# The SSM input product with its weights stationary, frames streamed 512 at a time, and channels shuffled by DMA

**Profiler page.** One profiled execution on the slowest core, in us unless ns is written; L12 is line 12 of the kernel. 1 busy time (PEld: TensorE's weight loads), 2 busy tenths in 40 slices (PEclk: granted clock), 3 DMA queues, 4 the chain that ended last, 5 costly groups with the idle time before them and its releaser, 6 DMA issues.

```text
span 615.5 us, 8950 instructions; the slowest of 8 cores (598.4 to 615.5 us)
## 1 busy us (share of the span) xinstructions
PE 509.4 (83%) x3481; PEld 425.5 (69%) x3483; DVE 327.1 (53%) x653; ACT 213.4 (35%) x397; POOL 277.0 (45%) x193
## 2 busy tenths in 40 slices
PE   2599966995859499929778999995979999999991
PEld 0276635884758388818666858674857999999890
DVE  6599899812584773716914186352243335234413
ACT  2451422722122161510234365142434343343520
POOL 4152422322425219574660111043844867888750
PEclk9999877785858678967979997697987999999996
DMA  7986727385850127354047733145752665445202
GB/s 226 286 286 183 176 35 212 62 182 119 219 136 18 53 49 237 111 171 140 34 163 194 257 105 103 68 135 208 268 178 94 233 242 185 138 171 172 69 1 91
DMA packets 39454, 92.48 MB, mean 150 GB/s; under 512 B 11172, under 2 KB 18116, under 8 KB 39268
## 3 DMA queue, kind: packets, MB, share of 16 engines
q1 hardware_dynamic: 31152, 81.15, 41.6%
q10 hardware_dynamic: 8260, 10.75, 7.7%
HBM read 81.65 MB, written 5.98 MB: 142 GB/s over the span
## 4 chain that ended last, share of the span: by engine, by line
PE 59%; DVE 18%; DMA 8%; POOL 5%; issue 4%; ACT 2%; SPq 1%; ACTq 1%; POOLq 0%; DVEq 0%
PE banks L506 14%; PE banks L507 13%; PE banks L508 13%; DVE ssm L1613 4%; PE banks L490 3%; PE banks L829 3%; DMA ssm_scratch<-kvr 3%; DMA raw<-in_ada 2%; PE banks L688 2%; DMA u_rows<-in_cols 2%; PE banks L603 2%; PE banks L561 1%; DVE ssm L1592 1%; PE banks L575 1%; PE banks L801 1%
## 5 line engine op out<-in xcount | busy, mean ns | idle before, releaser
L1272 POOL TENSOR_TENSOR pair<-raw,pair 128x1024 fp32r<-128x1024 f32 x66 | 157.9, 2414 | 141.6 <-ACT pair L873 141.6
L506 PE MATMUL banks<-hh,pair 128*128 128x288 f32 (+3 forms) x496 | 156.5, 315 | 14.4 <-DVE hl L1677 7.5
L507 PE MATMUL banks<-hl,pair 128*128 128x288 f32 (+3 forms) x496 | 152.6, 308 | 0.0
L508 PE MATMUL banks<-hh,pair 128*128 128x288 f32 (+3 forms) x496 | 151.9, 306 | 0.0
L506 PEld LDWEIGHTS banks<-hh,pair 128*128 128x128 f32 x496 | 96.8, 195 | 29.8 <-issue 10.2
L507 PEld LDWEIGHTS banks<-hl,pair 128*128 128x128 f32 x496 | 97.3, 196 | 0.6
L508 PEld LDWEIGHTS banks<-hh,pair 128*128 128x128 f32 x496 | 96.9, 195 | 0.5
L873 ACT ACTIVATE pair<-raw 128x1024 fp32r<-128x1024 f32 x66 | 67.9, 1054 | 56.3 <-DMA raw<-in_dense 53.4
L490 PE MATMUL banks<-raw,vecs 128*2 128x512 f32 x192 | 31.5, 740 | 25.8 <-DMA raw<-in_ada 25.8
L506 PE MATMUL banks<-pair 128*128 128x512 f32 x56 | 26.4, 471 | 11.9 <-ACT frames_mem L915 8.4
L506 PE MATMUL banks<-pair,hh 128*128 128x512 f32 x80 | 36.2, 452 | 0.0
(11 more groups left out here) (269 smaller groups left out, 936.9 us busy)
## 6 DMA issues: line engine op xcount, KB each, us to landing
raw<-in_dense SPq DMA_DIRECT2D x66, 512.0 KB, 4.8
raw<-in_ada SPq DMA_DIRECT2D x48, 512.0 KB, 5.7
u_rows<-frames_mem ACTq DMA_DIRECT2D x16, 256.0 KB, 5.0
raw<-ssm_scratch SPq DMA_DIRECT2D x8, 512.0 KB, 6.5
raw<-in_cols SPq DMA_DIRECT2D x5, 512.0 KB, 14.0
u_rows<-in_cols SPq DMA_DIRECT2D x4, 512.0 KB, 12.9
late<-in_fold SPq DMA_DIRECT2D x4, 512.0 KB, 10.3
late<-in_cols SPq DMA_DIRECT2D x4, 512.0 KB, 7.2
```

What stands on the lines that cost most here:

```text
L506: pe.matmul(o, ah, bh, start=first_, stop=False)
L507: pe.matmul(o, ah, bl, start=False, stop=False)
L508: return pe.matmul(o, al, bh, start=False, stop=last_)
L1272: pool.tensor_tensor(lo, slot(("dense", n)), hi.bitcast(F32), ALU.subtract)\
```

**Timings so far.**

| | before |
|---|---|
| time, median of 3 | 623.46 us (617.76 to 624.75) |
| span of the profiled execution, slowest core | 615.5 us (cores 598.4 to 615.5) |
| TensorE busy | 509.4 us, 83% |
| VectorE busy | 327.1 us, 53% |
| ScalarE busy | 213.4 us, 35% |
| GpSimd busy | 277.0 us, 45% |
| DMA | 92.48 MB in 39,454 packets, mean 150 GB/s, 11,172 packets under 512 B |
| mean granted TensorE clock, slowest core | 0.853 |

**Computes.**

```python
# trunk(x, c, ...), layer 0 (even); layer 1 is a short convolution block
mod = c @ w_ada[layer] + b_ada[layer]
shift, scale, gate = jnp.split(mod[:, None, :], 3, axis=-1)
h = rms_norm(x, norm_g[layer]) * (1.0 + scale) + shift
z = h @ w_in_even[e]
q, k, v, g_a, u, g_s = jnp.split(z, EVEN_SPLITS, axis=-1)
...
o_s, hT_re, hT_im = ssm_branch(u, h0_re, h0_im, ...)
mixed = jnp.concatenate([o_a * jax.nn.silu(g_a), o_s * jax.nn.silu(g_s)], axis=-1)
x = x + gate * (mixed @ w_out_even[e])

def ssm_branch(u, h0_re, h0_im, ...):
    ug = uf.reshape(B, T, SSM_GROUPS, SSM_GROUP)          # 32 groups of 16 channels
    bu_re = jnp.einsum('gpc,btgc->btgp', bb_re, ug)       # 64 complex states for each group
    bu_im = jnp.einsum('gpc,btgc->btgp', bb_im, ug)
    ...
    _, _, hr, hi = lax.associative_scan(combine, elems, axis=1)
    y = jnp.einsum('gcp,btgp->btgc', c_re, hr) - jnp.einsum('gcp,btgp->btgc', c_im, hi)
    y = jax.nn.gelu(y.reshape(B, T, SSM_WIDTH) + d * uf)
    a, gl = jnp.split(y @ w_glu + b_glu, 2, axis=-1)
    return a * jax.nn.sigmoid(gl), hr[:, -1], hi[:, -1]
```

**Patch.** The weights of the SSM's input (`u0` to `u3`, unscaled) are split once and become the stationary operand. The frames are loaded with channels on the partitions, scaled by the adaptation's scale, split in a high part (ScalarE) and a low part (VectorE), and stream past 512 at a time, in four batches. The result has channels on the partitions; VectorE multiplies it by a row of inverse root mean squares that TensorE has broadcast, ScalarE adds a bias, and eight DMAs for each batch shuffle it into chunk order. TensorE's input turns and the bias row go. The last batch is normalised and shifted before it is split, stays in `hh` and `hl`, and is the input of the projections; their own load and normalisation go. The stores of `C` and of the Toeplitz rows and the order of loads on the queue change with it.

The core of the diff:

```diff
-NTILE = SEQ // P
 NB = 4
-TPB = NTILE // NB
-NC = TPB * P // L
+TOK = SEQ // NB
+NC = TOK // L
 NS = DEC // L
 NY = 1 + OWN // L + NS
 Y0 = NC - OWN // L - 1
+AT0 = TOK - PCOLS
+HCOLS = TOK + DEC + 2
+MID = (4, 5, 6)
+ALL = (4, 5, 6, 0, 1, 2, 3)
...
+    dense = lambda name: [("dense", INDEX[name])]
+    cols = lambda b: [("cols", 4 * b + i) for i in range(4)]
+    seq = dense("u0") + [("ada", i) for i in range(8)]
+    for i in range(4):
+        seq += [("cols", i)] + (dense(f"u{i + 1}") if i < 3 else [])
+    seq += cols(1) + [("ada", i) for i in range(8, 16)] + cols(2) + cols(3)
     ada = 16
-    for name in DENSE:
...
-        fold_w = late[:, 0:4 * SLOT].rearrange("p (i n) -> p i n", i=4)
-        xw = late[:, 0:KT * W].rearrange("p (k n) -> p k n", k=KT)
...
-        hh = sb("hh", [P, KT, W], F32R)
-        hl = sb("hl", [P, KT, W], F32R)
+        hh = sb("hh", [P, KT, HCOLS], F32R)
+        hl = sb("hl", [P, KT, HCOLS], F32R)
+        wh, wl = [y[:, :, AT0:AT0 + W] for y in (hh, hl)]
...
+            def store_c():
+
+                sp.wait_ge(E["c_set"], 1)
+                by_pair = c_store.rearrange("p (q g m) -> p q g m", g=2, m=P)
+                for r, src in enumerate((cpow, cpow_im)):
+                    for gg in range(2):
+                        sp.dma_start(by_pair[HD * r:HD * r + HD, :, gg, :],
+                                     src[HD * gg:HD * gg + HD, :, 1:, :].rearrange("p q j c -> p q (j c)"))\
+                            .then_inc(E["c_stored"], 16)
...
+            def move_frames(b):
+
+                sp.wait_ge(E["u_ready"], 8 * (b + 1))
+                if b:
+                    sp.wait_ge(*filled(f"x{b - 1}_i1"))
+                else:
+                    sp.wait_ge(E["c_stored"], 64)
+                    sp.wait_ge(*filled("tz3_1"))
+                for j in range(L):
+                    sp.dma_start(uT[CH * j:CH * j + CH, :, 0:NC],
+                                 uc[b][:, :, NC * j:NC * j + NC]).then_inc(E["u_moved"], 16)
...
+            def load_own():
+
+                for dst, src in ((kc, t_in["k_cache"]), (v_sb[:, 5, :], t_in["v_cache"]), (rope, t_in["rope"])):
+                    sp.dma_start(dst, src).then_inc(E["kv_loaded"], 16)
+                sp.wait_ge(E["part_lo"], 8 * NB)
+                sp.wait_ge(E["ada_turned"], 2)
+                sp.dma_start(x, t_in["x0"]).then_inc(E["x_loaded"], 16)
...
+                if (kind, i) == ("cols", 1):
+                    load_constants()
+                elif (kind, i) == ("cols", 11):
+                    clear_store()
+                elif (kind, i) == ("dense", INDEX["q2"]):
+                    store_c()
+                    move_frames(0)
+                    store_k()
+                    load_own()
+                    move_sample()
+                    move_frames(1)
+                elif (kind, i) == ("dense", INDEX["q3"]):
+                    move_frames(2)
+                elif (kind, i) == ("dense", INDEX["ga0"]):
+                    move_frames(3)
+                elif (kind, i) == ("dense", INDEX["ga3"]):
+                    load_masks()
 
             sp.wait_ge(E["y_ready"], KT)
...
-            def frames_tile(t):
-
-                o = take(pe, f"u{t}")
-                pe.wait_ge(E["x_split"], t + 1)
-                xh, xl = [kt8(p) for p in x_parts(t)]
-                for k in range(KT):
-                    if t == 0:
-                        pe.wait_ge(E["w_folded"], k + 1)
-                    wh, wl = [kt8(p, 2)[:, k % 2, :] for p in parts(k // 2)]
-                    mm = three(o, (xh[:, k, :], xl[:, k, :]), (wh, wl), k == 0, k == KT - 1)
-                mm.then_inc(fills(f"u{t}"), 1)
-
-            def mean_squares(g):
-
-                o = take(pe, f"ms{g}")
+            def frames(b, *ks):
+
+                for k in ks:
+                    if b == 0 and k % 2 == 0:
+                        pe.wait_ge(E["split"], k // 2 + 1)
+                    pe.wait_ge(E["part_lo"], 8 * b + k + 1)
+                    hi, lo = w_u(k)
+                    for a in range(4):
+                        o = take(pe, f"u{b}_{a}") if k == 0 else bank(f"u{b}_{a}")
+                        at = slice(P * a, P * a + P)
+                        mm = three(o, (hi[:, at], lo[:, at]), (hh[:, k, 0:TOK], hl[:, k, 0:TOK]), k == 0, k == KT - 1)
+                        if k == KT - 1:
+                            mm.then_inc(fills(f"u{b}_{a}"), 1)
+                    if k < KT - 1:
+                        mm.then_inc(E["k_used"], 1)
+
...
-            def bias_row():
-
-                pe.wait_ge(E["mod_set"], 2)
-                o = take(pe, "brow")
-                for k in range(KT):
-                    mm = pe.matmul(o, mods(0, 0, k, 0).to_broadcast([P, P]), kt8(fold_w[:, k // 2, :], 2)[:, k % 2, :],
-                                   start=(k == 0), stop=(k == KT - 1))
-                mm.then_inc(fills("brow"), 1)
...
+            def frame_rows(b):
+
+                o = take(pe, f"nb{b}")
+                pe.wait_ge(E["frame_diag"], b + 1)
+                pe.matmul(o, ones[:, :], frame_diag.rearrange("p t n -> p (t n)"), start=True, stop=True)\
+                    .then_inc(fills(f"nb{b}"), 1)
+                if b == 0:
+                    o = take(pe, "nbs")
+                    pe.matmul(o[:, 0:DEC], ones[0:DEC, :], sample_diag, start=True, stop=True)\
+                        .then_inc(fills("nbs"), 1)
+
+            def sample_inputs():
+
+                o = take(pe, "su")
+                pe.wait_ge(E["hs_lo"], 2)
+                for a in range(4):
+                    at = slice(P * a, P * a + P)
+                    for k in range(KT):
+                        hi, lo = w_u(k)
+                        mm = three(o[:, (DEC + 2) * a:(DEC + 2) * (a + 1)], (hi[:, at], lo[:, at]),
+                                   (hh[:, k, TOK:HCOLS], hl[:, k, TOK:HCOLS]), k == 0, k == KT - 1)
+                mm.then_inc(fills("su"), 1)
 
             def b_powers(n):
                 if n == 0:
-                    pe.wait_ge(E["const_loaded"], 16 * 4)
...
-            def turn_inputs(b):
-
-                at, by_group = NC * (b % 2), u_rows[:, :, :].rearrange("p j m -> p (j m)")
-                for i in range(NUT):
-                    pe.wait_ge(E[f"u_moved{i}"], 16 * TPB // NUT * (b + 1))
-                for a in range(4):
-                    o = take(pe, f"ut{b}_{a}")
-                    for i in range(8):
-                        mm = pe.transpose(o[:, i * NC:(i + 1) * NC], by_group[at:at + NC, 8 * a + i::GROUPS],
-                                          ident[at:at + NC, at:at + NC])
-                    mm.then_inc(fills(f"ut{b}_{a}"), 1)
-                if b == NB - 1:
...
-                            pe.wait_ge(E["u_turned"], 4 * b + 4)
+                            pe.wait_ge(E["u_moved"], 16 * L * (b + 1))
...
-            for t in range(3):
-                frames_tile(t)
-            ada_pair(4)
-            frames_tile(3)
-            ada_pair(5)
-            frames_tile(4)
-            ada_pair(6)
-            frames_tile(5)
-            mean_squares(0)
-            ada_pair(7)
-            frames_tile(6)
+            frames(0, *range(KT))
+            frame_squares(0)
+            b_powers(0)
+            b_powers(1)
+            frame_rows(0)
+            for n in range(2, 8):
+                b_powers(n)
+            for k in range(4):
+                frames(1, k)
+                ada_pair(4 + k)
+            frames(1, 4, 5)
             ada_turn(1)
-            bias_row()
-            mean_squares(1)
-            frames_tile(7)
-            for n in range(8):
-                b_powers(n)
+            frames(1, 6, 7)
+            frame_squares(1)
+            sample_inputs()
+            frame_rows(1)
+            frames(2, 0, 1)
+            frame_squares(2)
+            frames(2, 2)
+            frame_rows(2)
+            frames(2, 3)
+            frame_squares(3)
             for m in range(4):
                 toeplitz_rows(m)
-            frames_tile(8)
-            frames_tile(9)
-            mean_squares(2)
-            turn_inputs(0)
-            frames_tile(10)
+            frames(2, 4)
+            frame_rows(3)
+            frames(2, 5, 6, 7)
+            frames(3, 0, 1, 2)
             chunk_states(0)
-            frames_tile(11)
-            turn_inputs(1)
-            mean_squares(3)
-            frames_tile(12)
+            frames(3, 3, 4, 5, 6, 7)
             chunk_states(1)
-            frames_tile(13)
-            norm_sums(0)
-            norm_rows(0)
-            frames_tile(14)
-            frames_tile(15)
-            turn_inputs(2)
-            project("v", 0, W, ready=("h_lo", lambda k: 2 * k + 2))
+            project("v", 0, W)
             chunk_states(2)
-            for i in range(4):
-                sample_inputs(i)
             turn_values()
             project("k", 0, W)
             project("q0")
             ada_pair(8)
             project("q1")
```

(233 more changed lines are left out.)

667 lines of the change are left out of this document (275 added, 392 removed).

**Estimate beforehand.** The prediction took the first 290 us as bound by a chain of short handovers, no single engine. Some 32 us off TensorE's path and 15 us of handovers, less 10 us for shuffles, gave 623.5 - 37 = 586 us, range 564 to 614.

**Outcome.** Change in run time: +3.7%.

| | before | after |
|---|---|---|
| time, median of 4 | 620.61 us (615.6 to 624.75) | 637.53 us (636.6 to 640.35) |
| ratio to before | | 1.0367, 95% interval 1.0315 to 1.0419 |
| span of the profiled execution, slowest core | 615.5 us | 634.8 us (cores 625.7 to 634.8) |
| TensorE busy | 509.4 us | 500.1 us |
| VectorE busy | 327.1 us | 311.5 us |

The kernel became 3.7% slower, and every engine has less to do. So time was lost in waits, not in work added overall. The clock over the whole kernel is no cause: TensorE's mean granted clock on the slowest core was 0.853 before and 0.869 after.

The account below looks back on a forecast made before the run.

Parts of the forecast that it names:

- The step on TensorE's work: In the first 290 us, TensorE loses 39.8 us of turns, bias row and normalisation, gains 7.6 us of broadcasts: net some 32 us.
- The step on handovers: In the first 290 us, handovers per tile become handovers per batch, taken to save another 15 us.
- VectorE's work: Stays about equal: loses about 60 us, gains about 55 us, including 32 splits of 512 columns (24 us).
- The shuffles: 4,096 runs of 256 bytes per batch on the weights' queue; first hidden behind the frames, the other three charged 10 us.
- the strongest counter-case: All four shuffles paid in full, about 64 us before chunk states and weight loads, giving some 640 us.
- What follows is unchanged: After the third batch's chunk states, which should begin about 37 us earlier, the rest of the kernel keeps its time.

**Why the prediction was wrong.**

The forecast was 586 us, faster by 37. Measured were 637.5 us, slower: by 17 against the median of 620.6 us before, and by 23 by the ratio of 1.0367.

**The main cause.** Two costs of the new form lie on the path ahead of the scores. The first is the sample's small product, now with the weights stationary: with its operands' roles put back the kernel took 625.2 us in place of 637.5, so it makes 12.3 us of a loss of 23. The second is the sums of squares, which ScalarE and VectorE make by turns over one buffer while the batch's eviction waits: with them cut to an eighth the kernel took 621.5 us, 16.0 us less. With both edits it took 606.4 us, beside 614.2 us for the kernel before. The two figures are not of one kind. The first compares two forms of the same work. The second leaves out work that the kernel before did too, where TensorE waited 6.0 us for it; how much of the 16.0 us is loss against that kernel is not shown.

**The step on TensorE's work** listed what leaves (input turns, bias row, the projections' own normalisation, 39.8 us) and what comes (four row broadcasts, 7.6 us), net 32 us. What it left out is the sample's product. That went from 24 matmuls of 512 columns in 6.6 us to 96 of 34 columns in 17.6 us, 11 us in the trace and 12.3 us in the time. The rest of the list is borne out: of its terms 26.5 us were busy time and 13.3 us waits, 26.5 less 7.6 and less the 11 are 7.9 us, and TensorE's busy time fell by 9.3 us. Few moving columns do not make a matmul cheap when each has a new stationary tile: at full clock the pitch was 111 ns for 34 columns, and 231 ns for 512. The Trainium skill, "TensorE: Matmul & The Clock Gate", section "LDWEIGHTS (loading the stationary operand)", prices a load by its columns, about P / 1.2 ns, which as an estimate is 107 ns for 128; the 111 ns agree. The Trainium skill, "TensorEngine Tiling (Array Packing)", section "When to Use Tiling", proposes to swap the operands, together with column tiling, where the moving side has 64 columns or fewer; the swap alone, without tiling, gave 12.3 us here.

**The step on handovers** said that per-batch handovers in place of per-tile ones save 15 us. This is the mechanism that failed. TensorE's waits for evictions did fall, from 15.9 to 5.8 us. But its wait for the sums of squares rose from 6.0 to 12.1 us, and three others came in: 9.6 us for the second half of the powers, which stands in VectorE's order behind the first batch's sums and root, 6.4 us for the low parts of frames, and 5.3 us for ScalarE behind its squares. Together that is 39.2 us in place of 21.9, so 17 us more and not 15 less. The program's order suggests why: four tiles of 128 could stand in TensorE's queue while sums, roots and evictions of earlier tiles ran, and a batch of 512 holds four banks at once, whose eviction waits for the squares of all four parts, the closing product, the root, the diagonal and the broadcast row. With the squares thin, the waits for the sums and behind ScalarE fell from 17.4 to 2.5 us and the kernel by 16.0; the 9.6 us for the powers stayed in every run.

**VectorE's work** was forecast as about equal, with 24 us for 32 splits. Its busy time fell from 327.1 to 311.5 us, so the work as such was no cause; it waited instead, 14.0 us of it in one piece for the sample's product.

**The shuffles** were charged with 10 us, and the strongest counter-case had 64 us for them and named 640 us. The time came within 3 us of that number by another mechanism, so that nearness is luck. The estimate took its price from a store to DRAM that stood alone in the chain (15.91 us), while these moves run beside frames and projections: TensorE waits once for one, for 3.3 us. With runs of 8 KB in place of 256 bytes the kernel took 637.5 us, the same. Whether the 10 us were right stays open, since the chain holds 12.7 us of the third batch's shuffle (eight issues and a landing of 8.0 us, which start only when the batch before has freed the buffer), and no run took the shuffle itself out. The Trainium skill, "DMA: Bandwidth & Descriptors", section "Why small descriptors are slow (HBM only)", says that transfers within SBUF are spared the penalty of short runs. The traces differ from it here: the moves of 128 KB landed in a median of 6.1 and 5.9 us with the short runs and 4.1 us with the long ones. The long runs also stay within their partitions, so the length of a run alone is not shown as the reason.

**"What follows is unchanged"** holds from 366 us on and fails just before: the stage of the SSM's outputs took 21.1 us in place of 17.4. TensorE waited there with no releaser in the profile for 6.4 us, 2.9 before. Each Toeplitz tile now arrives by eight DMAs of 64 KB and not by one of 512 KB; that this is the reason was not tried.

**What stays open.** With both costs out the kernel stood 8 us below the one before, and 37 were forecast. The trace of that run still has 40.5 us of waits for adaptation tiles and 9.6 us for the powers. Those for adaptation tiles are the largest growth of all: 25.8 us before and 39.2 after the change, of which 14.2 and 21.7 stand ahead of the first frames. An earlier first split on GpSimd brought the frames forward by 4.4 us and the end by about 2.8 us in two executions. In each of the six edited kernels the first scores moved forward by 2.3 to 3.6 us more than the end did (medians of the eight cores), and no run shows where that is lost. The rest was not divided by a run.

**What to carry to other kernels.**

When operands change roles, list every product that shares the stationary side, small ones too, and price each by the number of stationary tiles it loads (111 ns each here at full clock), not by its columns alone. When tiles are gathered into batches, follow one batch from its last matmul to the moment its banks are free, engine by engine, and ask what else each engine can do meanwhile; a buffer that two engines fill and empty by turns puts both of their times on that path, some 6 us for each batch here. That total busy time falls says nothing about either.

**What the runs showed of the hardware.**

- TensorE's granted clock fell while it worked without a gap. The 96 matmuls of 34 columns began at a pitch of 111 ns; the clock was 0.81 on average from 127.6 to 133 us and 0.50 (1.2 GHz) from 133 to 145 us, with TensorE busy for all of both. From 125 to 131 us it was 1.00 (2.4 GHz). With 24 matmuls of 512 columns in the same place it stayed at 1.00; with only twelve of 34 columns it fell between 129 and 130 us, TensorE having had no work from 128.7 us on.
- At the lower level the pitch of these narrow matmuls was 213 ns, nearly twice the 111 ns, as the start times show:

```profile
133.06 0.38 PE L557 MATMUL banks<-hl,pair 128*128 128x34 f32 x1
133.27 0.38 PE L558 MATMUL banks<-hh,pair 128*128 128x34 f32 x1
133.49 0.38 PE L556 MATMUL banks<-hh,pair 128*128 128x34 f32 x1
```

- With 16,384 fewer DMA packets under 512 bytes the time was the same here: 637.53 us with 24,704 of them, 637.50 us with 8,320 and the shuffle in runs of 8 KB. The single moves of 128 KB within SBUF did land sooner, in a median of 4.1 us in place of 6.1 and 5.9.
